# Kept rows of the up gathers dealt evenly to the partitions of each ring slot

**Profiler page.** How to read it: one execution, slowest core, us unless ns; L and a number is a source line. 1 busy time by engine, 2 the same in 40 slices (tenths; PEclk the granted TensorE clock), 3 DMA queues, 4 the chain that set the end, 5 groups by cost and what they waited for, 6 DMA issues and landing times.

```text
span 396.4 us, 5747 instructions; the slowest of 8 cores (394.7 to 396.4 us)
## 1 busy us (share of the span) xinstructions
PE 287.7 (73%) x1970; PEld 110.6 (28%) x1970; DVE 137.4 (35%) x223; ACT 118.7 (30%) x241; POOL 125.5 (32%) x141
## 2 busy tenths in 40 slices
PE   0698666878668586476355449888999899895685
PEld 0233222336223111042014212222222454542222
DVE  0600814500100021207035689999986100200001
ACT  2021101000500123011010275999897465200001
POOL 0000000024000000000684238898987676164000
PEclk9999998899855798758655557999999899996588
DMA  7999999999999999999999999999999999999991
GB/s 222 322 338 348 340 342 344 347 343 336 321 337 332 352 348 336 349 349 331 315 337 343 341 335 350 333 346 325 329 337 334 336 335 338 337 339 327 332 308 62
DMA packets 18927, 129.61 MB, mean 327 GB/s; under 512 B 2600, under 2 KB 2984, under 8 KB 3368
## 3 DMA queue, kind: packets, MB, share of 16 engines
q1 hardware_dynamic: 9074, 65.22, 48.5%
q0 software_dynamic: 9392, 63.26, 47.2%
q10 hardware_dynamic: 434, 0.76, 0.6%
HBM read 132.83 MB, written 0.26 MB: 336 GB/s over the span
## 4 chain that ended last, share of the span: by engine, by line
SPq 41%; PE 21%; DMA 17%; DVE 9%; issue 7%; ACT 3%; POOL 1%; POOLq 0%; DVEq 0%; ACTq 0%
SPq L314 38%; DMA ring<-in_weights 10%; DMA ring<-in_up,index 7%; PE ps L810 7%; DVE ring L1069 5%; PE ps L792 4%; PE ps L836 4%; ACT same L546 3%; SPq L318 2%; PE ps L839 1%; PE ps L821 1%; PE ps L661 1%; PE ps L795 1%; PE ps L771 1%; SPq L320 1%
## 5 line engine op out<-in xcount | busy, mean ns | idle before, releaser
L414 POOL DMA_INDIRECT ring<-in_down,index x32 | 49.4, 1544 | 119.2 <-DVE index L1054 101.9
L546 ACT ACTIVATE same<-ps,small 128x1024 f32<-128x1024 f32 (+7 forms) x80 | 76.5, 962 | 26.2 <-PE ps L792 19.7
L1069 DVE SCALAR_TENSOR_TENSOR ring<-ring,xrep 128x2048 f32<-128x2048 f32 x32 | 71.8, 2291 | 18.3 <-DMA ring<-in_down,index 18.1
L587 PE MATMUL ps<-ring,hg 128*64 128x512 f32 x192 | 50.5, 656 | 27.0 <-DMA ring<-in_weights 13.7
L810 PE MATMUL ps<-same,spread 128*32 128x512 f32 (+3 forms) x288 | 53.3, 591 | 3.4 <-DVE spread L1078 3.3
L410 POOL DMA_INDIRECT ring<-in_up,index_up x31 | 42.5, 1371 | 22.4 <-PE ps L839 10.8
L836 PE MATMUL ps<-ring,spread 128*32 128x384 f32 x248 | 37.3, 604 | 10.7 <-DMA ring<-in_up,index_up 10.4
L587 PE MATMUL ps<-ring,xg 128*32 128x512 f32 x128 | 24.5, 833 | 26.7 <-DMA ring<-in_weights 26.7
L792 PE MATMUL ps<-code 32*128 32x512 bf16 (+3 forms) x144 | 33.8, 386 | 9.6 <-ACT same L546 8.1
L587 PEld LDWEIGHTS ps<-ring,hg 128*64 128x64 f32 x192 | 14.5, 148 | 56.3 <-issue 56.2
L587 PE MATMUL ps<-ring,mix 128*32 128x512 f32 x128 | 22.0, 773 | 9.9 <-DMA ring<-in_weights 9.7
(11 more groups left out here) (173 smaller groups left out, 274.4 us busy)
## 6 DMA issues: line engine op xcount, KB each, us to landing
ring<-in_weights SPq DMA_DIRECT2D x60, 1024.0 KB, 33.5
pool_w<-in_pool_w SPq DMA_DIRECT2D x1, 1024.0 KB, 37.1
keys<-in_keys SPq DMA_DIRECT2D x1, 1024.0 KB, 33.5
hT<-in_hT ACTq DMA_DIRECT2D x1, 512.0 KB, 3.7
ring<-in_down,index POOLq DMA_INDIRECT x32, 30.0
ring<-in_up,index_up POOLq DMA_INDIRECT x31, 26.1
out<-out_sb SPq DMA_DIRECT2D x1, 192.0 KB, 2.1
vec<-in_vec ACTq DMA_DIRECT2D x1, 160.0 KB, 9.2
```

What stands on the lines that cost most here:

```text
L414: nc.gpsimd.indirect_dma_start(rows[:, :], None, down_d, bass.IndirectOffsetOnAxis(ap=index[:, i:i + 1], axis=0)).then_inc(s_rows[load % R ...
L546: nc.scalar.activation(same[n % len(same)][:, lo - h * SPLIT:hi - h * SPLIT], seen.rearrange("p a c -> p (a c)")[:, lo - h * SPLIT:hi - h ...
L587: m = matmul(ps[part:part + width, bank, :], stationary[:, k0 + k, :], ring[c % RING][:, k * COLS:(k + 1) * COLS], start=(r == 0 and k * w ...
L1069: v_.scalar_tensor_tensor(out=rows, in0=rows, scalar=1.0, in1=xrep[:], op0=ALU.mult, op1=ALU.mult, accum_out=hidden[:, i:i + 1]).then_inc( ...
```

**Old kernel.**

- median of 3 runs: 398.95 us (398.16 to 399.13)
- profiled execution: 398.0 us, span of its slowest core 396.4 us
- spans of the 8 cores: 394.7 to 396.4 us
- busy, share of the span: PE 73%, DVE 35%, ACT 30%, POOL 32%
- DMA over the span: 129.61 MB, mean 327 GB/s
- queue of the gathers (q0): 9392 packets, 63.26 MB, 47.2% of 16 engines' span
- queue of the weights (q1): 9074 packets, 65.22 MB, 48.5%
- one `up` gather: 26.1 us from issue to landing (median of 31)

**Computes.**

```python
def peer_ffn(xn, wq, keys, down, up):
    q = (xn @ wq).reshape(B, T, PEER_HEADS, 2, PEER_HALF)
    s = jnp.einsum("bthpd,hpnd->bthpn", q, keys).astype(jnp.float32)
    sv, si = lax.top_k(s, PEER_TOPK)
    cand_score = (sv[..., 0, :, None] + sv[..., 1, None, :]).reshape(B, T, PEER_HEADS, PEER_TOPK * PEER_TOPK)
    cand_idx = (si[..., 0, :, None] * PEER_NKEYS + si[..., 1, None, :]).reshape(B, T, PEER_HEADS, PEER_TOPK * PEER_TOPK)
    top_score, pos = lax.top_k(cand_score, PEER_TOPK)
    expert_idx = jnp.take_along_axis(cand_idx, pos, axis=-1)
    gate = jax.nn.softmax(top_score, axis=-1).astype(xn.dtype)
    ...
    def block(args):
        xb, ib, gb = args
        u = jnp.take(down, ib, axis=0)
        hidden = jnp.einsum("rd,rhkd->rhk", xb, u)
        act = gb * jax.nn.gelu(hidden, approximate=False)
        v = jnp.take(up, ib, axis=0)
        return jnp.einsum("rhk,rhkd->rd", act, v)
...
h = h + peer_ffn(rms_norm(h, ffn_norm_g[l]), ...)
h = rms_norm(h, final_norm_g)
```

**Patch.** The kept slots are ranked over all tiles (`rank_batch`: how many kept slots stand before this one), and a kept slot's seat is its rank modulo 128. A matrix of zeros and ones for each tile (`dealt`) says which slot goes to which partition; `seat_of` orders the seats so that 16 seats in a row lie in 16 different groups of partitions: partition 64a + 32b + 4c + d has seat 8a + 64b + c + 16d. TensorE moves the indices by that matrix (`seat_batch`) and, half by half, the merged weights (`deal_weights`). The number of rows fetched stays the same. The steps that make an `up` index go from GpSimd (five small instructions for each batch of four tiles) to VectorE (`mark`, `put`, `aim`) and TensorE, and are put at fixed places among the dot products and the comparisons. VectorE's multiplication of the weights by `keep` goes away. The first 27 `up` tiles are applied with one matmul of 512 columns for each quarter in place of one of 384 and one of 128; before tile 27 the sum is copied out by ScalarE and put back into the two banks by two matmuls. The constants, buffers and semaphores that this needs are added.

```diff
@@ -81,7 +81,15 @@
 MERGE_ROW = 17
 USES = ([("same", n) for n in range(ROW_END[MERGE_ROW])] + [("merge", 0)]
         + [("same", n) for n in range(ROW_END[MERGE_ROW], len(SAME))] + [("merge", 1)])
-UP_AFTER_ROW = {18 + i: i for i in range(9)}
+UP_AFTER_ROW = {19 + i: i for i in range(9)}
+
+
+AWAY = 1000.0
+MARK_AFTER_DOT, PUT_AFTER_DOT, AIM_AFTER_DOT = {13: 0, 20: 1, 26: 2, 30: 3}, {15: 0, 22: 1, 28: 2}, {18: 0, 24: 1, 30: 2}
+RANK_AFTER = {22: 0, 38: 1, 52: 2, 59: 3, 67: 4, 74: 5, 78: 6}
+PLACE_AFTER = {27: 0, 42: 1, 57: 2, 70: 4, 76: 5, 79: 6}
+TURN_AFTER = 61
+WHOLE = 27
 QUARTERED = 1
...
@@ -337,6 +360,9 @@
         nc.gpsimd.iota(part_id, [[0, 1]], base=0, channel_multiplier=1,
                        allow_small_or_imprecise_dtypes=True).then_inc(iota_ready, 1)
         nc.gpsimd.iota(shifts[:], [[1, BITS]], base=0, channel_multiplier=0).then_inc(shifts_ready, 1)
+
+        nc.gpsimd.iota(seat_of[:], [[8, 2], [64, 2], [1, 8], [16, 4]], base=0, channel_multiplier=0,
+                       allow_small_or_imprecise_dtypes=True).then_inc(seat_of_ready, 1)
         step = 0
...
@@ -363,35 +389,12 @@
         bound = nc.gpsimd.to_reg(EXPERTS - 1)
         bound_4 = nc.gpsimd.to_reg(4 * EXPERTS - 1)
-        def aim(b):
-
-            tiles = slice(BATCH * b, BATCH * (b + 1))
-            pool.wait_ge(same_kept, ROW_END[BATCH * (b + 1) - 1])
-            nc.gpsimd.tensor_tensor(later_2[:, tiles, :], later[:, tiles, 0:2], later[:, tiles, 2:4],
-                                    ALU.add).then_inc(index_up_step, 1)
-            pool.wait_ge(index_up_step, 5 * b + 1)
-            nc.gpsimd.tensor_tensor(skip[:, tiles], later_2[:, tiles, 0], later_2[:, tiles, 1],
-                                    ALU.add).then_inc(index_up_step, 1)
-            pool.wait_ge(index_up_step, 5 * b + 2)
-            nc.gpsimd.tensor_scalar(skip[:, tiles], skip[:, tiles], 1.0, float(EXPERTS), ALU.min,
-                                    ALU.mult).then_inc(index_up_step, 1)
-            pool.wait_ge(index_up_step, 5 * b + 3)
-            if b == 0:
-                pool.wait_ge(index_f_ready, 1)
-            nc.gpsimd.tensor_tensor(skip[:, tiles], skip[:, tiles], index_f[:, tiles],
-                                    ALU.add).then_inc(index_up_step, 1)
-            pool.wait_ge(index_up_step, 5 * b + 4)
-            nc.gpsimd.tensor_copy(index_up[:, tiles], skip[:, tiles]).then_inc(index_up_step, 1)
-            pool.wait_ge(index_up_step, 5 * b + 5)
-
         for n, (is_up, i) in enumerate(GATHERS):
             load, quartered = CHUNKS + n, i - (TILES - QUARTERED)
             if not is_up and i % TOPK == 0:
                 pool.wait_ge(index_ready, i // TOPK + 1)
-            if is_up and i == 0:
-                nc.gpsimd.tensor_copy(index_f[:], index[:]).then_inc(index_f_ready, 1)
             if is_up and i % BATCH == 0:
-                aim(i // BATCH)
+                pool.wait_ge(index_up_ready, i // BATCH + 1)
             if is_up and quartered >= 0:
                 for b in range(4):
                     nc.gpsimd.tensor_scalar(index_4[:, quartered, b:b + 1], index_up[:, i:i + 1], 4.0, float(b),
...
@@ -548,6 +551,8 @@
                                  bias=not_all, accum_out=later[:, i, h:h + 1]).then_inc(same_kept, 1)
         nc.scalar.activation(small[:, 17:18], ones[:, 0:1], ACT.Sqrt)
+        act.wait_ge(up_used, WHOLE)
+        nc.scalar.activation(sum_sb[:], ps[:, B_UP[0], :], ACT.Copy).then_inc(sum_kept, 1)
         act.wait_ge(piece_done, PIECES - 1)
         nc.scalar.activation(junk2[:, 0:HEAD], ps[:, B_UP[0], 0:HEAD], ACT.Square,
                              accum_out=ssq4[:, 0:1]).then_inc(sq4, 1)
...
@@ -751,9 +756,7 @@
         pe.wait_ge(h1_sq, 4)
         for b in range(4):
             quarter = slice(b * OWN, (b + 1) * OWN)
-            matmul(ps[quarter, B_UP[0], 0:HEAD], ident[:, 0:OWN], h1[:, b * COLS:b * COLS + HEAD], start=True, stop=False)
-            m = matmul(ps[quarter, B_UP[1], 0:PIECE], ident[:, 0:OWN], h1[:, b * COLS + HEAD:(b + 1) * COLS],
-                       start=True, stop=False)
+            m = matmul(ps[quarter, B_UP[0], :], ident[:, 0:OWN], h1[:, b * COLS:(b + 1) * COLS], start=True, stop=False)
         m.then_inc(h1_added, 1)
         pe.wait_ge(index_ready, BLOCKS)
         pe.wait_ge(s_fg, 16)
...
@@ -822,6 +825,44 @@
                            ident[rows, rows], start=True, stop=True)
             m.then_inc(extra_merged, 1)
+        def rank_batch(b):
+
+            pe.wait_ge(keep_ready, b + 1)
+            if b:
+                pe.wait_ge(counted, b)
+                pe.wait_ge(index_up_ready, b)
+            first, after = BATCH * b, BATCH * (b + 1)
+            matmul(ps[:, B_RANK, first:after], before[:], keep[:, first:after], start=True, stop=False)
+            for i in range(first, after - 1):
+                matmul(ps[:, B_RANK, i + 1:after], ones_bf[:], keep[:, i:i + 1].broadcast_to((P, after - 1 - i)),
+                       start=False, stop=False)
+            matmul(ps[:, B_RANK, first:after], ones_bf[:], kept_before[:, b:b + 1].broadcast_to((P, BATCH)),
+                   start=False, stop=True).then_inc(ranked_slots, 1)
+
+        def seat_batch(b):
+
+            pe.wait_ge(dealt_ready, b + 1)
+            if b == 0:
+                pe.wait_ge(index_f_ready, 1)
+            for i in range(BATCH * b, BATCH * (b + 1)):
+                m = matmul(ps[:, B_RANK, TILES + i:TILES + i + 1], dealt[i // HALF][:, i % HALF, :], index_f[:, i:i + 1], start=True,
+                           stop=True)
+            m.then_inc(seated, 1)
+
+        def deal_weights(half):
+
+            pe.wait_ge(extra_added, half + 1)
+            for j in range(HALF):
+                i = HALF * half + j
+                m = matmul(ps[:, B_DEALT, j * OWN:(j + 1) * OWN], dealt[half][:, j, :], spread[:, i, :], start=True, stop=True)
+            m.then_inc(weights_dealt, 1)
+
+        def put_back():
+
+            pe.wait_ge(sum_kept, 1)
+            matmul(ps[:, B_UP[0], 0:HEAD], ident[:], sum_sb[:, 0:HEAD], start=True, stop=False)
+            matmul(ps[:, B_UP[1], 0:PIECE], ident[:], sum_sb[:, HEAD:COLS], start=True, stop=False)
+
         def stay_busy():
             for _ in range(BUSY):
...
@@ -832,6 +873,12 @@
             pe.wait_ge(merged, i // HALF + 1)
             wait_loaded(pe, up_load(i))
             rows = ring[up_load(i) % RING][:, :].rearrange("p (j b c) -> p b j c", j=PIECES, b=4)
+            if i < WHOLE:
+                for b in range(4):
+                    m = matmul(ps[b * OWN:(b + 1) * OWN, B_UP[0], :], spread[:, i, :], rows[:, b, :, :],
+                               start=False, stop=(i == WHOLE - 1))
+                m.then_inc(up_used, 1)
+                return
             for b in range(4):
                 matmul(ps[b * OWN:(b + 1) * OWN, B_UP[0], 0:HEAD], spread[:, i, :], rows[:, b, 0:PIECES - 1, :],
                        start=False, stop=False)
...
@@ -846,6 +893,13 @@
                 while collected < (len(SAME) if n else ROW_END[MERGE_ROW]):
                     collect(collected)
                     collected += 1
+                if n == 0:
+                    seat_batch(3)
+                else:
+                    rank_batch(7)
+                    apply(9)
+                    seat_batch(7)
+                    apply(10)
                 turn(u, n)
                 continue
             compare(u, n)
...
@@ -854,9 +908,19 @@
                 while collected < n - 1:
                     collect(collected)
                     collected += 1
+            if n in RANK_AFTER:
+                rank_batch(RANK_AFTER[n])
+            if n in PLACE_AFTER:
+                seat_batch(PLACE_AFTER[n])
+            if n == TURN_AFTER:
+                deal_weights(0)
             if ROW_END[i] == n + 1 and i in UP_AFTER_ROW:
                 apply(UP_AFTER_ROW[i])
-        for i in range(len(UP_AFTER_ROW), TILES - 1):
+        for i in range(11, TILES - 1):
+            if i == 13:
+                deal_weights(1)
+            if i == WHOLE:
+                put_back()
             apply(i)
             if BUSY_FROM <= i <= BUSY_TO:
                 stay_busy()
...
@@ -1083,12 +1150,39 @@
             dve.wait_ge(same_used, ROW_END[HALF * (half + 1) - 1])
             v_.tensor_copy(extra_sb[:, half, :], ps[:, B_EXTRA[half], :]).then_inc(extra_kept, 1)
-        def find_last(half):
-
-            tiles = slice(HALF * half, HALF * (half + 1))
-            v_.tensor_reduce(total[:, tiles], later[:, tiles, :], AX.X, ALU.add).then_inc(keep_step, 1)
-            dve.wait_ge(keep_step, 2 * half + 1)
-            v_.tensor_scalar(keep[:, tiles], total[:, tiles], 0.0, None, ALU.is_equal).then_inc(keep_step, 1)
+        def mark(b):
+
+            tiles = slice(BATCH * b, BATCH * (b + 1))
+            if b:
+                with nc.allow_low_precision("whole numbers up to 32"):
```

(95 more changed lines are left out.)

**Effect.** New time over old: 1.0541, so slower.

| | before | after |
|---|---|---|
| median, us | 398.81 (398.16 to 399.13) | 421.72 (417.14 to 421.88) |
| spans of the 8 cores in the profiled execution, us | 394.7 to 396.4 | 405.3 to 420.1 |

The change makes the kernel slower: the ratio to the kernel before is 1.0541, with a 95% interval of 1.0513 to 1.0570. That is 22.9 us, and the range of the prediction ended at 399.4 us.

A forecast was written before the change was run, and what follows sets the result against it. The prediction took the gathers' stage to be bound by DMA, with the added TensorE work hidden. 398.95 us less 3.0 us for the even end, rounded, gave 396.0 us, with a range of 394.2 to 399.4 us.

The forecast's parts named there:

- 3 us from even queues at the end: End of the gathers: some DMA engines run dry early; equal queues end 4.0 us earlier on core 6, taken as 3.0 us.
- 13 us of added TensorE work: TensorE: dealing the weights about 5 us, matmuls on the indices 5, ranks 3; some 10 us ahead of the second merge.
- the 26 us of transfers queued at the DMA engines: Up gathers: one lands 26.1 us after issue, so about that much work is queued and a 10 us delay stays hidden.
- 5 us for both dealings: Dealing the merged weights on TensorE: about 5 us, priced by the 2.46 us of a turn's 16 small float32 matmuls.
- The matmuls on the indices: TensorE moving the indices to their seats: 32 matmuls, estimated at 5 us.
- the way to the other side: New chain holds up VectorE and TensorE, second merge over 25 us late, DMA engines starve: near 402 us; slower had 0.15.

**Why the prediction was wrong.**

The prediction took the gathers of the up tiles to be bound by DMA, counted on 3 us from even queues at the end, estimated 13 us of added TensorE work, and held that this work hides behind the 26 us of transfers queued at the DMA engines. The outcome was 421.7 us instead of 396.0 us, where the kernel before takes 398.8 us.

**The main cause: TensorE became the bound, and the allowance for its added work was read from the wrong place.** On the slowest core it was busy for 326.1 us, 37.2 us more than on the same core before, and the last 40 us of its chain of waits before the final norm are TensorE's own work. The step that failed is that a late TensorE hides behind the 26 us of queued gathers: it had 11 us to spare. The queue of gathers tells how long the DMA engines can run on while TensorE is late. It doesn't tell how late TensorE may be. Behind the second merge TensorE has to apply most of the up tiles itself, and in the kernel before it had little to spare there:

```profile
core 6: us, PE busy (x) PEld busy (x) DVE busy (x) ACT busy (x) POOL busy (x), PEclk, DMA share, GB/s
344.00:391.00 47.00, 36.34 (x400) 15.49 (x399) 1.38 (x2) 0.00 (x0) 11.93 (x19) 0.75 0.90 306
```

TensorE was busy for 36.3 of the 47 us between the second merge and the last rows on this core, 36.0 us in the median of the eight. So there were 11 us to spare, not 26. (The idle matmuls that the kernel runs behind five of its last tiles count as busy in this; in the kernel after they take 4.9 us of the chain, and no kernel without them was run.)

The account below was made after the runs, from their own traces. It starts from the start of the second turn in the traces (median of 8 cores; 345.2 us in the kernel before). To its delay it adds the work put in behind it (the second dealing of the weights as measured, 1.0 us for the sum put back), takes off 2.0 us for two tiles that the new order applies ahead of the turn instead of behind it, and takes off the 11.0 us to spare. These are medians of the eight cores of the profiled execution, so they stand against the median span of the cores (395.2 us in the kernel before). The last column is the measured time, which goes by the slowest core.

| kernel | second turn, us | delay | second dealing | account | median span over before | time over before |
|---|---|---|---|---|---|---|
| the change | 370.6 | 25.4 | 5.6 | 19.0 | 20.1 | 22.9 |
| with the gathers' indices made on GpSimd as before | 368.1 | 22.9 | 4.1 | 15.0 | 14.6 | 19.1 |
| without the dealing of the weights | 366.5 | 21.3 | none | 9.3 | 8.1 | 9.9 |
| with both of these | 362.9 | 17.7 | none | 5.7 | 2.7 | 5.1 |
| the kernel before plus the dealing of the weights | 353.7 | 8.5 | 4.2 | 1.7 | 3.3 | 7.0 |

The account comes within 3.0 us of all five median spans. With the 26 us of the prediction in place of the 11 it would give 4.0 us for the change, where 20.1 us were measured. It says how a late second turn becomes a late end, and not why the turn is late.

The kernel after also has a hole in its DMA, a share of 0.30 from 340 to 360 us on the slowest core, where GpSimd waits for the dealt indices. It cost little: filling it, with the gathers' indices made without ranks and seats, took the change from 421.7 to 417.6 us only, and the intervals of the two overlap. Taking out the 32 matmuls and two copies that deal the weights took it to 408.5 us. With both out, 403.7 us is left, 5.1 us over the kernel before for the ranks, the seats and the sum put back.

**The size of the added work was off.** The prediction took 2.46 us, what the 16 small float32 matmuls of a turn took, for the price of 16 matmuls of the dealing, and so 5 us for both dealings. One took 3.93 us at the full clock and 6.97 us at the half one. In the profiled execution the first ran at the half clock on all eight cores and the second on four, so that the two took 11 to 14 us on a core. Of the kernel after, the dealing of the weights (line L857 of the kernel) on core 1 (minimum, median, maximum in ns), and then the second one on core 2 (start, us):

```profile
L857 PEld LDWEIGHTS ps<-spread,dealt x64: 288/333/338, 327.2 to 388.9; 128*128 128x128 f32 x64
L857 PE MATMUL ps<-spread,dealt x64: 401/401/423, 327.2 to 388.9; 128*128 128x32 f32 x64
```

```profile
371.75 3.93 PE L857 MATMUL ps<-spread,dealt 128*128 128x32 f32 x32
```

Two things went into that, the shape and the clock. A turn loads matrices of 32 partitions, and its 32 records took 2.46 us, 77 ns a record. With the 128x128 matrices of the dealing it was 3.93 us, 123 ns a record, at the full clock, and 6.97 us, 218 ns a record, at the half one. The matmuls on the indices were priced in the same way, at 5 us. They load 128x128 matrices too and took 1.05 us for 8 records at a granted clock of 1.00, so 8.4 us for all 64 (an estimate from that row). A turn, 2.46 us at the full clock, took up to 4.6 us: the first ran slower on four of the cores, the second on all eight, with 3.8 us as the least.

**The clock.** In the kernel before the granted clock was 1.00 during both turns of core 6. In the kernel after TensorE waits ahead of the first turn (2.49 us on every core). On cores 0, 1, 3 and 5 the clock falls to 0.50 and stays there until 338 to 344 us, through the turn, the dealing and the first comparisons behind it. On the other four the turn still runs at 1.00, and the clock is at 0.50 behind it until 331 to 338 us. The Trainium skill, "TensorE: Matmul & The Clock Gate", in the section "What's actually happening", says that the throttled clock is the default and that activity releases it. The trace agrees that a wait comes ahead of the fall; being busy as the profile counts it went together with the half clock here, 19.06 of 20 us on core 1 at 0.50.

Around the second turn the clock is at 0.50 again, on core 1 from about 375 to 394 us. Two tiles applied there took 3.57 us at 0.50, and one took 1.00 us at the full clock later on. The cores of one execution differ in this. Core 1, the last to end, and core 2, the first, from 300 us to their ends:

```profile
300.00:420.10 120.10, 110.46 (x732) 0.80 0.71 244
300.00:405.30 105.30, 95.77 (x700) 0.86 0.81 278
```

The columns are PE busy, granted clock, DMA share and GB/s. If the clock is either 0.50 or 1.00, core 1 spent 48 us of this at the half clock and core 2 29 us (an estimate from these clocks), and core 2 ended 14.8 us earlier. The four cores with 48 us and more ended at 415.5 to 420.1 us, the others at 405.3 to 415.1 us. On core 1 the two turns, the two dealings and these two tiles took about 12 us more than the same work at the full clock, by the rows above (an estimate). So the half clock has a large share in the 22.9 us. How much of it would come back at the full clock was not isolated: with eight wide bfloat16 matmuls added to each turn and each dealing the clock stayed at 0.50 from 320 to 340 us on the slowest core, and the kernel took 430.0 us.

**Where the wait ahead of the first turn comes from.** The prediction named it only as the way to the other side: VectorE works in order, and the new steps stand among its dot products. ScalarE's last GELU needs the last dot product, and it stands in ScalarE's order ahead of the comparisons that the first turn needs. Before, on core 6, and after, on core 1:

```profile
303.35 0.20 ACT L541 ACTIVATE gelu<-hidden 128x4 f32<-128x4 f32 x1 [0.21 <-DVE ring L1069]
```

```profile
310.95 0.20 ACT L549 ACTIVATION_READ_ACCUMULATOR same<-ps,small 128x1 f32 x1
314.50 0.20 ACT L544 ACTIVATE gelu<-hidden 128x4 f32<-128x4 f32 x1 [3.35 <-DVE ring L1136]
```

After 3.35 us of waiting for VectorE the GELU of core 1 comes at 314.50 us, where the same core had it at 302.85 us before; in the median of the eight cores it comes 7.2 us later. The first turn starts at 316.5 instead of 307.3 us (medians of the eight cores). These 9.2 us are over a third of the delay of the second turn. The other 16.2 us come between the two turns, where the first dealing alone takes 7.0 us; with both dealings out the second turn still began 21.3 us late. How the rest splits among the ranks, the seats and the half clock was not isolated. The way to the other side was thus seen, with the second merge over 25 us late as the second turn came to be (25.4 us), but priced at 402 us, because it too was priced by the DMA engines running dry and not by TensorE's work behind the merge.

**The gain at the end was over-sized too.** That the queues of the DMA engines are uneven was right. With the skipped rows spread evenly by a fixed mask, and nothing else changed, the kernel before took 397.1 instead of 398.6 us, with no fewer bytes moved. That is 1.4 us; the prediction had 3.0. It took the mean DMA share of the last 10 us for work that could end all at once, yet with equal rows the share still fell over about 4 us (0.89, 0.58, 0.12). The change dealt by the rule that partition 64a + 32b + 4c + d belongs to group 8a + c. The Trainium skill, "DMA: Bandwidth & Descriptors", in the section "The descriptor swizzle", states that engine numbers follow this rule for a transfer to 128 partitions. The traces agree as far as they show it: after the change the share of core 6 falls from 0.98 to 0.50 to 0.04 in steps of 2 us. That is the mean of the 16 engines and no test of the rule engine by engine.

**What to carry to other kernels.**

How much later an engine may reach a point is set, by the account above, by the idle time it has between that point and the end, less what is added behind. It isn't the depth of the queue that another engine lives on meanwhile; check the engine's busy time behind the point in a window. Price a small float32 matmul by a row with the same shape of stationary operand and at the clock that the stretch will have. And where a step is put into an in-order engine, look at what else waits for that engine: here a GELU of four columns carried the delay from VectorE to TensorE.

**What the runs showed of the hardware.**

- A small float32 matmul shows as two records. With a 128x128 stationary operand and 32 columns a record took 123 ns at the full clock (3.93 us for 32) and 218 ns at the half one (6.97 us for 32); with one column it took 131 ns at the full clock (1.05 us for 8). With 32 partitions of stationary operand and 32 columns it was 77 and 142 ns (2.46 and 4.55 us for 32).
- TensorE was busy for 19.06 of 20 us at a granted clock of 0.50, with short matmuls of the dealing and also with ones of 256 to 480 columns among them.
- The eight cores of one execution spent different times at the half clock, and those that spent most ended last (48 us and 420.1 us against 29 us and 405.3 us).
- Equal numbers of rows for each group of partitions brought 1.4 us and left a fall of the DMA share over 4 us.
